# Experts' weight blocks of half depth and double width, with two more block slots

## The diff under test

Gate and up blocks of a two-group step are cut the other way: half the depth (four chunks) of 1024 columns, so two blocks for gate and two for up; the bytes are the same. A one-group step keeps blocks of full depth and 512 columns. The products of a step go over the first half of the depth from one block and over the second from the other; the first half's block is freed in the middle of the last round that reads it. In this stage alone the ring has eight slots: two more lie in memory that earlier stages use for other tensors, and their first loads wait for the last readers of that memory. The loading order of a step becomes gate, gate, up, up, and then the two down blocks of the step before; in the last step the two down blocks of the step before come first, and TensorE takes those down products first. ScalarE's and VectorE's pieces follow the new arrangement of tiles.

```diff
+LATE = 2
...
+    def columns_in(q, key, name):
+
+        m, now = steps[q]["m"], steps[q]["groups"]
+        c0, deep = 512 * (now[0] % per), KD // len(now)
+        steps[q][key] = [block((name, m, slice(k, k + deep), slice(c0, c0 + 512 * len(now))), P, deep, 512 * len(now))
+                         for k in range(0, KD, deep)]
...
+        if q < len(steps):
+            if q == len(steps) - 1:
+                for i in late:
+                    lower(i)
+                late = []
+            columns_in(q, "gate", "moe_w_gate_2")
+            columns_in(q, "up", "moe_w_up_2")
+        for i in late:
+            lower(i)
...
+        late = sb("late", [P, LATE * SLOT])
+        mid = late[:, 0:2560]
...
+        def slot_before(n):
+
+            j = n - first_slot
+            if j < SLOTS or n >= past_slots:
+                return n - SLOTS
+            return n - SLOTS - LATE if j >= SLOTS + LATE else None
...
+                if slot_before(n) is None:
+                    sp.wait_ge(*lane.of(("used", memory_read)))
+                    sp.wait_ge(*lane.of(("turned", crossed, 1, 1)))
+                elif n >= SLOTS:
+                    sp.wait_ge(*lane.of(("used", slot_before(n))))
                 load(n, src)
...
                     for k in range(KD):
-                        for j, (i, w, c) in enumerate(parts):
-                            m = i // per
-                            o = columns_of(m).start + TILE * c
-                            last = pe.matmul(b[TILE * j:TILE * j + TILE, :], xs[side(m) % 2][:, k, o:o + TILE],
-                                             views[w][:, k, :], start=(k == 0), stop=(k == KD - 1))
-                    last.then_inc(*lane.tick(filled[r], ("full", r, n), *[("used", w) for w in release]))
...
+                        if k % deep == 0:
+                            views = {w: slot(steps[q][w][k // deep]) for w, _, _ in parts}
+                        for j, (w, h, c) in enumerate(parts):
+                            last = pe.matmul(b[TILE * j:TILE * j + TILE, :], x[:, k, TILE * c:TILE * c + TILE],
+                                             views[w][:, k % deep, 512 * h:512 * h + 512], start=(k == 0), stop=(k == KD - 1))
+                        if k == deep - 1 < KD - 1 and release:
+                            last.then_inc(*lane.tick(down_done, *[("used", steps[q][w][0]) for w in release]))
+                    last.then_inc(*lane.tick(filled[r], ("full", r, n), *[("used", steps[q][w][-1]) for w in release]))
+
+                def rounds_of(q):
+
+                    many, one = TILES[steps[q]["m"]] == 3, len(steps[q]["groups"]) == 1
+                    if many and one:
+                        return [("d", [("gate", 0, c) for c in range(3)], ["gate"]),
+                                ("d", [("up", 0, c) for c in range(3)], ["up"])]
+                    if many:
+                        return [("d", [("gate", 0, 2), ("gate", 1, 0), ("gate", 0, 0), ("gate", 0, 1)], []),
+                                ("d", [("gate", 1, 1), ("gate", 1, 2), ("up", 0, 0), ("up", 0, 1)], ["gate"]),
+                                ("s", [("up", 0, 2), ("up", 1, 0), ("up", 1, 1), ("up", 1, 2)], ["up"])]
+                    if one:
+                        return [("d", [(w, 0, c) for w in ("gate", "up") for c in range(2)], ["gate", "up"])]
+                    return [("d", [(w, h, c) for h in range(2) for c in range(2)], [w]) for w in ("gate", "up")]
```

More of the change, by code:

```diff
@@ L446, in plan @@
     per = D_EXP // 512
[L447 to L454, removed]
+    steps = [{"m": m, "groups": list(range(per * m + g, per * m + min(g + 2, per)))}
+             for m in range(EXPERTS) for g in range(0, per, 2)]
+    downs = {}
+    def columns_in(q, key, name):
[3 more added lines that the diff above has]
+                         for k in range(0, KD, deep)]
     def lower(i):
         m, g = divmod(i, per)
-        flat[i]["down"] = block(("moe_w_down_2", m, slice(4 * g, 4 * g + 4), slice(0, D)), P, 4, D)
+        downs[i] = block(("moe_w_down_2", m, slice(4 * g, 4 * g + 4), slice(0, D)), P, 4, D)
+    first_slot = len(blocks)
     for q in range(len(steps) + 1):
[L462 to L470, removed]
+        late = steps[q - 1]["groups"] if q else []
+        if q < len(steps):
[7 more added lines that the diff above has]
+            lower(i)
+    stage("first_slots", steps=steps, downs=downs, first=first_slot, loose=True)
     first = len(blocks)
@@ L498, in build @@
     expert_stages = [s for kind, s in stages if kind == "experts"]
+    first_slot = min([s["first"] for kind, s in stages if kind == "first_slots"], default=len(blocks))
+    past_slots = min([s["first"] for s in expert_stages], default=len(blocks))
+    crossed = max([s["attended"] for kind, s in stages if kind == "route"], default=None)
+    memory_read = max([s["blocks"][0][0] for _, s in stages if s.get("lhs") == "memT"], default=None)
     used_blocks = {b[0] for _, s in stages for b in s.get("blocks", [])}
     for _, s in stages:
+        used_blocks |= {b for q in s.get("steps", []) for key in ("gate", "up") for b in q[key]}
+        used_blocks |= set(s.get("downs", {}).values())
         for g in s.get("groups", []):
@@ L527, in build @@
         down_done, counted = sem("down_done"), sem("counted")
-        slot_landed = [sem(f"slot_landed{n}") for n in range(SLOTS)]
+        slot_landed = [sem(f"slot_landed{n}") for n in range(SLOTS + LATE)]
         bias_landed = [sem(f"bias_landed{n}") for n in range(BIAS_SLOTS + 2 * T)]
@@ L554, in build @@
         ident = sb("ident", [P, P])
-        rope_t = sb("rope_t", [P, T, 3, 2, 16])
-        window = sb("window", [P, S])
+        rope_t = late[:, 7680:7872].rearrange("p (t a b c) -> p t a b c", t=T, a=3, b=2)
+        window = late[:, 7872:8128]
         negmax = sb("negmax", [P, 4, 2, T])
@@ L598, in build @@
         gate_at = gate_t[:, :, 24:24 + others]
-        order_s = DO[:, 0, 0:256]
+        order_s = flat[:, 3200:3456]
         earlier, every = QK[:, 0, 0, :], QK[:, 0, 1, :]
@@ L661, in bias_tile, with slot_at, slot_view @@
             return NF[:, c:c + T * S].rearrange("p (t s) -> p t s", t=T)
+        def slot_at(n):
+            if not first_slot <= n < past_slots:
+                return n % SLOTS
+            j = (n - first_slot) % (SLOTS + LATE)
+            return (first_slot + j) % SLOTS if j < SLOTS else j
+        def slot_before(n):
[3 more added lines that the diff above has]
+            return n - SLOTS - LATE if j >= SLOTS + LATE else None
+        def slot_view(n):
+            _, p, k, c = blocks[n]
+            i = slot_at(n)
+            home = slots[:, i] if i < SLOTS else late[:, SLOT * (i - SLOTS):SLOT * (i - SLOTS + 1)]
+            return home[0:p, 0:k * c].rearrange("p (k c) -> p k c", k=k)
         turned_at = {(0, 0): 0, (0, 1): 1, (1, 1): 2, (1, 0): 3}
@@ L754, in load @@
             def load(n, src):
-                _, p, k, c = blocks[n]
-                dst = slots[0:p, n % SLOTS, 0:k * c].rearrange("p (k c) -> p k c", k=k)
                 with nc.allow_non_contiguous_dma(reason="narrow weights"):
-                    sp.dma_start(dst, src).then_inc(*lane.tick(slot_landed[n % SLOTS], ("weights", n), by=16))
+                    sp.dma_start(slot_view(n), src).then_inc(*lane.tick(slot_landed[slot_at(n)], ("weights", n), by=16))
             expert_of = {}
@@ L792, in _ @@
             for s in expert_stages:
-                for n in range(max(s["first"] - SLOTS, 0), s["first"]):
+                final = {slot_at(n): n for n in range(max(s["first"] - SLOTS - LATE, 0), s["first"])}
+                for n in final.values():
                     sp.wait_ge(*lane.of(("used", n)))
@@ L804, in _ @@
                     added = {sem.name: count for sem, count in lane.since(start)}
[L805 to L808, removed]
+                    for i in range(SLOTS):
+                        sp.wait_ge(*lane.of(("weights", final[i])))
+                        sp.sem_inc(slot_landed[i], added[slot_landed[i].name])
             for t in range(T):
@@ L949, in slot @@
                 pe.wait_ge(*lane.of(("weights", n)))
-                _, p, k, c = blocks[n]
-                return slots[0:p, n % SLOTS, 0:k * c].rearrange("p (k c) -> p k c", k=k)
+                return slot_view(n)
             def turn(s):
@@ L1454, in scatter, with first_slots, tiles @@
                             *lane.tick(s_full, ("full", "s", n), ("given", m)))
[L1456 to L1462, removed]
+            def first_slots(steps, downs):
+                per = len(downs) // EXPERTS
+                def tiles(q, r, parts, release):
+                    m, one = steps[q]["m"], len(steps[q]["groups"]) == 1
+                    deep = KD if one else KD // 2
+                    x = xs[side(m) % 2][:, :, columns_of(m)]
                     b, n = bank(lane, r)
@@ L1534, in down_few @@
                     (b, n), = open_sums(i)
```

(123 more changed lines are left out.)

53 lines of the change are left out of this document (21 added, 32 removed).

## What the kernel has to compute

```python
def moe_swiglu(x, w_router, w_gate, w_up, w_down):
    logits = (x @ w_router).astype(jnp.float32)
    top_val, top_idx = lax.top_k(logits, TOP_K)
    top_w = jax.nn.softmax(top_val, axis=-1)
    gate = jnp.einsum('bsk,bske->bse', top_w,
                      jax.nn.one_hot(top_idx, N_EXPERTS, dtype=jnp.float32)).astype(x.dtype)
    y = jnp.zeros_like(x)
    for e in range(N_EXPERTS):
        h = jax.nn.silu(x @ w_gate[e]) * (x @ w_up[e])
        y = y + gate[..., e:e + 1] * (h @ w_down[e])
    return y
```

## Baseline

| | |
|---|---|
| median of 3 runs | 2397.64 us (2396.14 to 2400.37) |
| profiled execution, its own time | 2396.58 us |
| profiled span | 2394.8 us |
| TensorE matmul busy | 2278.6 us (95%) |
| VectorE busy | 462.7 us (19%) |
| ScalarE busy | 363.6 us (15%) |
| experts' first product starts | 1473.54 us |
| HBM read | 554.60 MB |
| chain that ended last | PE 83%, DMA 12% |

### One profiled run, no edit

One profiled execution on the slowest core, in us unless ns is written; L12 is line 12 of the kernel. 1 busy time (PEld: TensorE's weight loads), 2 busy tenths in 40 slices (PEclk: granted clock), 3 DMA queues, 4 the chain that ended last, 5 costly groups with the idle time before them and its releaser, 6 DMA issues.

```text
span 2394.8 us, 31828 instructions
## 1 busy us (share of the span) xinstructions
PE 2278.6 (95%) x13831; PEld 1339.9 (56%) x13831; DVE 462.7 (19%) x1189; ACT 363.6 (15%) x907; POOL 108.1 (5%) x188
## 2 busy tenths in 40 slices
PE   8999999999999999999999999998899899989996
PEld 5769775778767667777657775332233223223322
DVE  3241002332000542200021624010111011101012
ACT  1330000151000241200011612100010001001100
POOL 2202000010000020100000200000000000000000
PEclk9799999999999999999998998999999899989997
DMA  9615424674434273243335244999999999999995
GB/s 308 206 24 207 163 88 145 157 212 175 141 131 147 69 258 138 98 176 125 125 106 212 67 150 163 355 380 394 393 378 390 395 392 377 392 393 394 385 392 226
DMA packets 246085, 564.30 MB, mean 236 GB/s; under 512 B 9832, under 2 KB 25384, under 8 KB 245944
## 3 DMA queue, kind: packets, MB, share of 16 engines
q1 hardware_dynamic: 236504, 536.95, 62.1%
q0 software_dynamic: 9440, 25.28, 3.6%
HBM read 554.60 MB, written 7.60 MB: 235 GB/s over the span
## 4 chain that ended last, share of the span: by engine, by line
PE 83%; DMA 12%; ACT 2%; POOL 1%; DVE 1%; issue 1%; SPq 0%; DVEq 0%; ACTq 0%
PE ps_d L1469 16%; DMA slots<-in_moe_w_up 8%; PE ps_a L1222 8%; PE ps_d L1222 8%; PE ps_a L1020 6%; PE ps_s L1239 5%; PE ps_x L1239 5%; PE ps_a L995 5%; PE ps_x L1521 4%; PE ps_s L1469 3%; PE ps_x L1132 3%; PE ps_s L1065 3%; PE ps_x L1065 3%; PE ps_x L1527 2%; PE ps_a L1206 2%; PE ps_d L1206 2%
## 5 line engine op out<-in xcount | busy, mean ns | idle before, releaser
L1469 PE MATMUL ps_d<-slots,N 128*32 128x512 f32 x1856 | 224.2, 625 | 32.1 <-DMA slots<-in_moe_w_up 32.0
L1469 PE MATMUL ps_d<-slots,hT 128*32 128x512 f32 x1856 | 223.2, 624 | 26.3 <-DMA slots<-in_moe_w_up 25.8
L1222 PE MATMUL ps_a<-hT,slots 128*128 128x256 f32 x864 | 190.9, 379 | 0.0
L1222 PE MATMUL ps_d<-hT,slots 128*128 128x256 f32 x864 | 190.9, 379 | 0.0
L1222 PEld LDWEIGHTS ps_a<-hT,slots 128*128 128x128 f32 x864 | 164.2, 190 | 27.0 <-issue 5.7
L1222 PEld LDWEIGHTS ps_d<-hT,slots 128*128 128x128 f32 x864 | 164.4, 190 | 22.0
L1469 PEld LDWEIGHTS ps_d<-slots,N 128*32 128x32 f32 x1856 | 66.5, 115 | 177.8 <-issue 170.0
L1469 PEld LDWEIGHTS ps_d<-slots,hT 128*32 128x32 f32 x1856 | 64.8, 115 | 172.8 <-issue 162.4
L2662 DVE TENSOR_TENSOR proj<-proj,ps_d 64x512 f32<-64x512 f32 (+1 forms) x60 | 41.2, 686 | 580.4 <-ACT proj L1941 196.4
L1020 PE MATMUL ps_a<-hT,slots 128*128 128x256 f32 (+1 forms) x768 | 144.2, 349 | 1.9 <-ACT hT L1761 1.5
L1020 PEld LDWEIGHTS ps_a<-hT,slots 128*128 128x128 f32 x768 | 127.5, 193 | 19.0 <-issue 5.6
(11 more groups left out here) (390 smaller groups left out, 2312.8 us busy)
## 6 DMA issues: line engine op xcount, KB each, us to landing
slots<-in_moe_w_gate SPq DMA_DIRECT2D x56, 2048.0 KB, 14.8
slots<-in_moe_w_up SPq DMA_DIRECT2D x56, 2048.0 KB, 17.5
slots<-in_moe_w_down SPq DMA_DIRECT2D x56, 2048.0 KB, 17.2
slots<-in_ffn_w_gate_up SPq DMA_DIRECT2D x20, 2048.0 KB, 9.1
slots<-in_ffn_w_down SPq DMA_DIRECT2D x10, 2048.0 KB, 7.8
slots<-in_w_in SPq DMA_DIRECT2D x7, 2048.0 KB, 9.0
slots<-in_ff_w_gate SPq DMA_DIRECT2D x5, 2048.0 KB, 8.9
slots<-in_ff_w_up SPq DMA_DIRECT2D x5, 2048.0 KB, 8.4
```

What stands on the lines that cost most here:

```text
L1222: last = pe.matmul(b[:, f * S:(f + 1) * S], v[:, k, (f0 + f) * P:(f0 + f + 1) * P], hT[:, k, :], start=(k == 0), stop=(k == KD - 1))
L1469: last = pe.matmul(b[TILE * j:TILE * j + TILE, :], xs[side(m) % 2][:, k, o:o + TILE], views[w][:, k, :], start=(k == 0), stop=(k == KD - 1))
```

## Forecast, written ahead of the run

The prediction took weight transfers to bound the experts' stage; 24 us from longer rows, 10 us from two early blocks and 4 us from closed gaps made about 38 us, giving 2360 us, between 2348 and 2379.

## Timing with the edit

Run time went down by 1.6%.

The changed kernel took 2357.82 us (median of 4 runs, 2352.81 to 2363.72) against 2396.89 us before (4 runs, 2394.07 to 2400.37). The ratio is 0.9837, with a 95% interval of 0.9808 to 0.9867, so the kernel is 39 us faster; the interval of the ratio leaves 32 to 46 us.

The account below looks back on a forecast made before the run.

Parts of the forecast that it names:

- the largest term: Experts' stage: 4 KB rows cut a gate or up block from 5.40 to 5.11 us; 84 blocks, 24 us.
- The step that the transfers set the time: Experts' stage: DMA engines busy throughout from 1600 us (share 1.02 to 1.04), while TensorE waits 57.8 us for weights.
- the 10 us for two blocks started before the first product ends: Start of the experts' stage: two more blocks under way early, so two fewer to move behind the first expert, 10 us.
- The 4 us for gaps closed by the slots: Many-token experts: more slots close some gaps in the transfers (385 against 392 GB/s), put at 4 us.
- both terms: Experts' stage, the two extra slots: 10 us for two blocks loaded early and 4 us for closed gaps.
- the way to a slower kernel: Eight experts: held blocks stall the queue 5.4 us each, long rows bring nothing, about 2430 us; chance of slower 0.04.
- the new order of the last step: End of the experts' stage: the reversed last step leaves the tail about as it is; no gain counted.

## Looking back

### Why the prediction was right, and where a step of it missed

The prediction was 2360 us, between 2348 and 2379; measured were 2357.82 us. The sum was 38 us and the measured gain 39 us, but only the largest term held as it was put; that the sum came so close is in part luck, since a term sized too small and a price left out stand against each other.

The main cause of the gain is the length of the rows in memory. The prediction said that the gate and up blocks of two-group steps get rows of 4 KB in place of 2, that their transfers would go from 388 to 410 GB/s, and that this is worth 24 us. With the changed kernel's wide blocks loaded in halves along the columns, so that the rows are short again, the kernel took 2389.29 us at 394 GB/s; cut into as many transfers along the depth, with long rows, 2365.72 us at 406 GB/s. The difference is 24 us in medians and 24 us in the length of the experts' stage (913.3 against 889.2). The rates alone give about the same: the 295 MB that the changed kernel moves after 1600 us take, as an estimate, 22 us less at 406 GB/s than at 394. The second cause is the two slots more, below.

The step that the transfers set the time held. From 1600 to 2300 us the DMA share is 1.02 or more in every 100 us of both kernels, and the rate moves the time. The rate before was 382 to 394 GB/s over these stretches, not only 385 to 392 as the prediction read from two of them. TensorE's rounds did not change: the count of its products is the same, 13831.

The step that failed is the 10 us for two blocks started before the first product ends. With the extra slots' first loads held until TensorE had read the first gate block, the kernel took 2361.47 us, with a ratio of 0.9845 to the kernel before where the change has 0.9837, and the stage was as long as the changed kernel's (887.0 against 887.2 us). During the first expert TensorE sets the pace (busy 99 to 100 us of 100), and the queue has time to spare, so the late start is made up: counted from 35 us before the first product to 100 us after it, the weight queue moved 39.40 MB without the early loads and 39.42 MB with them. The lead of two blocks that the prediction counted is there, and with the size that it gave it, but it comes from the depth of the ring and not from when its first loads start: from 1440 to 1600 us the changed kernel moves 4.24 MB more than with six slots, which is two blocks, or 10 us of transfers.

The 4 us for gaps closed by the slots were too small. With six slots the changed kernel took 2382.27 us, and its stage was 22 us longer; between 1600 and 2300 us it moved 278.45 MB against 284.16, which is 14 us of transfers at 406 GB/s. With the old blocks, eight slots made the stage 14 us shorter, and the kernel took 2380.56 us against 2400.35; between 1600 and 2300 us it moved 275.15 MB against 272.46, which is 7 us at 394 GB/s. So the two slots together are worth 14 us (old blocks) and 22 us (wide blocks) in the stage, and by the ratios of all runs 19 and 21 us, where I had 14 for both terms. That they are worth more with the wide blocks is suggested by the single executions and not shown by the medians.

What I left out of the sum is a price of the new form itself. With eight slots and rows of 2 KB in both, the stage is 913.3 us long with the wide blocks and 907.3 us with the old ones, 6 us. The wide blocks are held longer, which the prediction had feared as the way to a slower kernel, at 5.4 us in each of eight experts, 43 us. But the 6 us also hold the new order of blocks and rounds and the two transfers in which each wide block came there (2 us in the stage with long rows), so how much of them is due to the holding is not shown; all of it together is far from 43 us. With six slots and wide blocks the queue does stand still in the many-token experts (DMA share 0.64 in one stretch of 10 us, where the lowest of the kernel before in the same 100 us is 0.88).

From one execution of each, the way from the kernel before to the changed kernel goes over two others: eight slots with the old blocks -14.0 us, the wide form in short rows +6.0, long rows with one transfer for each block -26.1, together -34.1 us, from a stage of 921.3 to one of 887.2. Such steps add up whatever their cause; what they show is the size of each. The medians moved by 39 us; the rest lies ahead of the stage (1.8 us in the profiled pair) and in the spread of the runs.

The prediction said that the new order of the last step, in which the down products of the step before come first, leaves the tail about as it is. With the last step put back in its old order the kernel took 2360.07 us, ratio 0.9838 against 0.9837. The medians show no difference, while the one profiled stage is 3.8 us shorter, so a few microseconds stay open.

### What to carry to other kernels

Where transfers set the time, look at how long the contiguous rows of each block are, and read the rate in stretches that hold only one kind of block: the gap between them, times the blocks that can be cut the other way, is the gain. An extra slot is worth what it lets the queue run on through stretches that the compute engine limits, so count the bytes moved in those stretches; here loads started early ahead of such a stretch brought nothing. When a block is held through more work, give it the slots for it in the same change: with six slots the wide blocks' stage was 22 us longer than with eight.

### What the runs showed that I had not expected

A stage that the transfers limit showed half of its gain as less busy time of TensorE (2278.6 to 2260.9 us for the same 13831 products). After a pause of 7.92 us the same 32 products took 6.57 us, at a granted clock of 0.54, in place of 3.61 at full clock, so shorter waits also give back clock: over the stage it rose from 0.96 to 0.98. That time is no gain of its own where transfers set the pace, since they go on during it (408 to 411 GB/s in the pause and in the slow product).

TensorE's waits moved to other blocks. Before, all of its waits for weights in this stage were for up blocks (57.8 us); with the new order 22.7 of 37.7 us are three waits for down blocks, which now come behind both gate and both up blocks. Putting only the last step back in its old order left them (22.5 us); what this order costs or gives elsewhere was not run.

The rate of short and long rows differs at sizes far from small: with eight slots 392 to 395 GB/s with gate and up blocks in rows of 2 KB and 403 to 409 with rows of 4 KB, in 100 us windows from 1600 to 2300 us, while halving the transfers from 2 MB to 1 MB left the mean at 406.
